# Other steps for the page batches of an attention stage, and another place for one product among the turned tiles

**Profile.** The page is one execution under the profiler, slowest core; times in us unless marked ns, Lnnn a source line. Parts: engine busy times, 40 slices in busy tenths (PEclk is TensorE's granted clock), DMA queues, the critical chain, the costliest instruction groups (busy, mean ns, idle before and its releaser), DMA issues. The chain is left out here.

```text
span 3485.6 us, 43298 instructions
## 1 busy us (share of the span) xinstructions
PE 3189.3 (92%) x13969; PEld 1733.3 (50%) x13969; DVE 1997.9 (57%) x3047; ACT 822.0 (24%) x1538; POOL 258.2 (7%) x482
## 2 busy tenths in 40 slices
PE   2999999999868979999989889999999999996998
PEld 0444444444433323333322357766776677663443
DVE  1788787788756747777857513443344334433324
ACT  1111111111124232232224023232323232322222
POOL 0000000000021211111111110000000000000000
PEclk8999999999979989999989889999999999997999
DMA  5566666666545655655554620000000000015463
GB/s 207 174 188 206 191 193 206 192 202 198 169 162 169 205 173 181 207 169 164 186 167 152 222 109 13 13 24 12 12 14 22 12 12 15 21 7 139 152 211 121
DMA packets 220824, 452.18 MB, mean 130 GB/s; under 512 B 37689, under 2 KB 61241, under 8 KB 219626
## 3 DMA queue, kind: packets, MB, share of 16 engines
q1 hardware_dynamic: 155850, 304.57, 28.1%
q0 software_dynamic: 26784, 88.63, 7.8%
q10 hardware_dynamic: 38032, 57.20, 4.9%
HBM read 394.32 MB, written 55.98 MB: 129 GB/s over the span
## 5 line engine op out<-in xcount | busy, mean ns | idle before, releaser
L524 PE MATMUL ep_PJ<-ep_w,ep_xT 128*128 128x512 f32 x1792 | 782.0, 595 | 10.4 <-ACT ep_xT L384 10.4
L524 PEld LDWEIGHTS ep_PJ<-ep_w,ep_xT 128*128 128x128 f32 x1792 | 337.6, 191 | 420.3 <-issue 413.9
L1932 PE MATMUL mb_B<-ml_w_zo,mp_xT 128*128 128x512 f32 x1024 | 446.4, 594 | 0.0
L445 DVE TENSOR_TENSOR ep_kpage<-ep_kpage,ep_q_bc 128x1024 f32<-128x1024 f32 x256 | 311.3, 1216 | 132.7 <-DMA ep_kpage<-in_cache_k_dram 132.7
L453 DVE TENSOR_REDUCE g_scores<-ep_kpage 128x1024 f32 (+1 forms) x256 | 311.4, 1216 | 11.5 <-DVE ep_kpage L445 3.4
L1184 DVE TENSOR_REDUCE g_after<-at_S 128x2 f32<-128x1024 f32 (+3 forms) x160 | 170.3, 1065 | 256.0 <-PE at_S L1339 146.8
L1932 PEld LDWEIGHTS mb_B<-ml_w_zo,mp_xT 128*128 128x128 f32 x1024 | 192.1, 190 | 230.2 <-issue 229.6
L1109 ACT ACTIVATE at_PT<-at_S,g_negc 128x512 f32<-128x512 f32 (+3 forms) x320 | 182.1, 620 | 516.4 <-PE at_S L1367 504.7
L1945 PE MATMUL mb_B<-mp_xT,kv_V_first 128*128 128x128 f32 x2048 | 252.5, 289 | 0.0
L1945 PEld LDWEIGHTS mb_B<-mp_xT,kv_V_first 128*128 128x128 f32 x2048 | 250.0, 206 | 0.0
L2448 PE MATMUL mb_B<-kv_V_first,ml_w_zo 128*128 128x512 f32 x512 | 222.5, 592 | 0.0
(11 more groups left out here) (499 smaller groups left out, 3671.6 us busy)
## 6 DMA issues: line engine op xcount, KB each, us to landing
ep_kpage<-in_cache_k_dram SPq DMA_DIRECT2D x512, 256.0 KB, 3.0
at_spage<-in_cache_v_dram SPq DMA_DIRECT2D x256, 256.0 KB, 3.7
at_vpage<-in_cache_v_dram POOLq DMA_DIRECT2D x256, 256.0 KB, 3.2
ep_w<-in_even_w_in_dram SPq DMA_DIRECT2D x8, 1796.0 KB, 22.8
ep_x<-in_x_prompt_dram SPq DMA_DIRECT2D x16, 512.0 KB
scratch_mix<-ep_mixed SPq DMA_DIRECT2D x16, 512.0 KB, 3.0
at_xh<-in_x_prompt_dram ACTq DMA_DIRECT2D x32, 256.0 KB, 3.4
at_stage<-scratch_mix POOLq DMA_DIRECT2D x32, 256.0 KB, 4.9
```

Source lines behind the costliest of these rows:

```text
L445: nc.vector.tensor_tensor(kpage[i][:], kpage[i][:], q_bc[r][:].unsqueeze(1).to_broadcast([P, 2, AW]), ALU.mult).then_inc(pr[i], 1)
L524: op = nc.tensor.matmul(BANK[name][:], xT[r][:, k, :], w[:, k, COL[name]:COL[name] + 512], start=k == 0, stop=k == KC - 1)
L1932: op = nc.tensor.matmul(B[banks[m]][:], xT[:, k, :], w_zo[:, k, col + 512 * m:col + 512 * m + 512], start=k == 0, stop=k == KC - 1)
```

**Old kernel.**

| What | Value |
|---|---|
| time, median of 3 runs | 3491.84 us (3488.9 to 3492.23) |
| the profiled execution's own time | 3487.19 us |
| its span in the profile | 3485.6 us |
| TensorE (PE) busy | 3189.3 us, 92% of the span |
| VectorE (DVE) busy | 1997.9 us, 57% |
| ScalarE (ACT) busy | 822.0 us, 24% |
| HBM traffic | 129 GB/s over the span |

**Reference program.**

```python
def fox_block(q, k, v, cq, ck, qpos, kpos):
    s = jnp.einsum('bqhd,bkhd->bhqk', q, k).astype(F32) * (q.shape[-1] ** -0.5)
    s = s + cq.swapaxes(1, 2)[:, :, :, None] - ck.swapaxes(1, 2)[:, :, None, :]
    s = jnp.where(kpos[None, :] <= qpos[:, None], s, -jnp.inf)
    p = jax.nn.softmax(s, axis=-1)
    return jnp.einsum('bhqk,bkhd->bqhd', p.astype(v.dtype), v)
# prompt: every query block of 128 against all keys up to it
# single tokens: k, v = the cached pages, kc[page_table] and vc[page_table], and the token's own
ya = att.reshape(B, L, A_WIDTH) * jax.nn.silu(za)
y = jnp.concatenate([ya, yb], -1) @ w_out
return (h + y).astype(h.dtype), (k, v, logf, vn)
```

**Patch.** The list of steps for the batches is made in another way. Before, a batch could stand only in a step without an output projection, and the steps were chosen by the middles of their estimated times. Now each batch takes the step, of all that are left, whose estimated end is nearest to an even distance, whether or not it holds a projection. And in the second step of a unit, the product of the sums (`z`) of the unit before is listed behind the step's other turned tiles, not ahead of them.

```diff
--- before.py
+++ after.py
@@ -852,27 +852,21 @@
                 return 7.2
             return slot2(i)[3] * 3.9 / 1000 + 0.3 + 1.2 * p1_at(i) + 7.1 * len(y_at[i]) + (strip_at[i] is not None)
 
-        spread = [pe_us(i) if i > 1 else 0.0 for i in range(STEPS)]
-        open_steps = [i for i in range(2, STEPS) if not y_at[i]]
-        strip_step, so_far, at = [], 0.0, 0
-        middle = []
+        ends, so_far = [], 0.0
         for i in range(STEPS):
-            middle.append(so_far + spread[i] / 2)
-            so_far += spread[i]
+            so_far += pe_us(i) + 1.06 * BATCHES / STEPS
+            ends.append(so_far)
+        apart = (ends[-1] - ends[1]) / BATCHES
+        strip_step = []
         for m in range(BATCHES):
-            want = (m + 0.5) * so_far / BATCHES
-            left = BATCHES - 1 - m
+            want = ends[1] + (m + 0.5) * apart
+            after = strip_step[-1] + 1 if m else 2
             if m and m % QUADS == 0:
-                copy = next(i for i in range(strip_step[-1] + 1, STEPS) if 3 <= i - first[unit_of[i]])
+                copy = next(i for i in range(after, STEPS) if 3 <= i - first[unit_of[i]])
                 copy_at[copy] = m // QUADS - 1
-                while open_steps[at] <= copy:
-                    at += 1
-            while len(open_steps) - 1 - at > left and abs(middle[open_steps[at + 1]] - want) <= abs(middle[open_steps[at]] - want):
-                at += 1
-            strip_step.append(open_steps[at])
-            strip_at[open_steps[at]] = m
-            at += 1
-
+                after = copy + 1
+            strip_step.append(min(range(after, STEPS), key=lambda i: abs(ends[i] - want)))
+            strip_at[strip_step[m]] = m
         copy_at[STEPS] = NB - SEQS - 1
 
         def vector_us(i):
@@ -897,8 +891,6 @@
             if i < STEPS:
                 u, j = slot2(i)[:2]
                 g, hp = u // HP, u % HP
-                if u and j == 1:
-                    here.append(("z", u - 1, 0))
                 events = [("q", u + 2, 0)] if u + 2 < UN else []
                 if hp == 0:
                     events = [("x", 4 * g + t, 0) for t in range(4)] + events
@@ -907,6 +899,8 @@
                 if hp >= 2:
                     events = events + [("x", 4 * g + 2 * hp - 4 + t, 1) for t in range(2)]
                 here += events[j * len(events) // count(u):(j + 1) * len(events) // count(u)]
+            if i < STEPS and u and j == 1:
+                here.append(("z", u - 1, 0))
             if i == STEPS:
                 here.append(("z", UN - 1, 0))
             if i - 1 in copy_at:
```

**After the run.** Faster: a run takes 1.1% less time than it did.

| What | Before | After |
|---|---|---|
| time, median | 3492.03 us (3488.9 to 3501.33, 4 runs) | 3454.93 us (3451.49 to 3459.18, 4 runs) |
| ratio to before, 95% interval | | 0.989 [0.9868, 0.9912] |
| the profiled execution's own time | 3487.19 us | 3454.79 us |
| its span | 3485.6 us | 3453.0 us |
| TensorE busy | 3189.3 us | 3176.4 us |

What follows compares the result with a forecast made beforehand. TensorE was taken to set the attention stage's pace, its largest wait being for page reloads. Savings of 33 + 6 + 2 less 6 taken back made 35 us, so 3457 us, range 3438 to 3483 us.

Steps and rivals of the forecast that it cites:

- the reload waits would largely go: Attention stage: most of TensorE's 40.8 us of waits for the one page buffer go, as projection steps take batches too.
- 8 us of waits left, 33 us saved: Attention stage: about 8 us of page waits stay where rounding to whole steps leaves two batches near each other.
- 6 us for the slow matmuls behind long waits: TensorE in the attention stage: long waits leave it slow; fewer of them were estimated to save 6 us.
- 2 us for placing the product of the sums last: Turned tiles: 7.9 us of waiting for the logarithm spared, but the product waits for a copy; 2 us counted.
- 6 us taken back by other waits: TensorE, more closely packed, meets VectorE's maxima more often (18.9 us of waits before); 6 us lost.
- the strongest way to the other side: New places closer in time than estimated, waits merely move, later reciprocal holds up scores: about 3500 us; chance of slower 0.05.

**Why the prediction was right, and which of its terms were off.**

The main cause of the measured 37 us (3492.03 to 3454.93 us, ratio 0.989 [0.9868, 0.9912]) is that TensorE waited less for the reload of the one buffer of four pages, 15.0 us in place of 40.8 us, and ran fewer matmuls at the lower of its two clock levels behind such waits, 12.9 us less busy time for the same instructions. The batches' new steps alone gave 3454.85 us, the whole gain; and in a kernel where these loads are halved (half the values left out) and double-buffered, so that nothing waits for them, old and new steps took the same time (ratios 0.9838 and 0.9842 to before).

- **That the reload waits would largely go, because batches may stand in projection steps: right.** With the same even-distance rule but projection steps closed to batches, 41.2 us of waits and nearly all of the time stayed (3483.87 us against 3489.43 us).
- **8 us of waits left, 33 us saved: too hopeful, because the reload's time is not fixed.** 15.0 us were left and 25.8 us saved. The prediction expected waits only where rounding to whole steps leaves two batches near each other; these gave 4.9 us (two batches 7.5 and 7.7 us behind the one before). The other 10.0 us fell on four batches 9.2 to 12.5 us behind the one before. The prediction had read from one reload that 9.0 us from start to start is enough; at these four the reload alone took 8.1 to 11.4 us, where its median over the stage was 6.6 us.
- **6 us for the slow matmuls behind long waits: half of what it was.** The busy time of TensorE fell by 12.9 us. The prediction showed only the batch itself, 1.91 us against 1.06 us, and gave no working for the 6 us, which is some seven such batches; but behind the wait of 4.90 us all the work from 1236 to 1240 us has a granted clock of 0.50 (1.2 GHz, the lower level), scores included. The Trainium skill, in "TensorE: Matmul & The Clock Gate", section "HAM oscillation — how this bites in real kernels", describes a kernel whose matmuls run slow after every wait for a DMA; the trace agrees, with 0.50 behind the waits of 4.90 and 3.54 us, and shows also a wait of 2.51 us with 1.00 behind it.
- **2 us for placing the product of the sums last: not seen in the whole change.** With the old batch steps this move alone gave 3 to 4 us (ratio 0.9989 [0.9979, 0.9998]), and no fall of idle time in the profile accounts for it. With the new steps it gave nothing: 3454.85 us with the product first, 3454.93 us with it last. The wait of 7.9 us for the logarithm became 7.9 us for copies. The prediction read that wait rightly for the most part, but 1.9 us of it was ScalarE standing until a projection's result was written, so that it could issue the next load into that buffer. Such a wait falls on whichever tile stands first: after the change, a copy waited for such a write while ScalarE stood idle for 4.84 us, and the product behind it waited 5.2 us.
- **6 us taken back by other waits: the sum came out by luck, the place was wrong.** Idle time fell by 19.7 us where the reload waits fell by 25.8 us, so 6.1 us came back. But the waits for VectorE's maxima, which the prediction named, grew only from 18.9 to 20.7 us. Another 1.6 us lie ahead of the stage, where the two kernels are the same. The largest growth was in turned tiles' waits for their own loads, from 17.8 to 21.8 us; some other waits fell.

In sum the profiled pair gives 25.8 + 12.9 - 6.1 = 32.6 us where 33 + 6 + 2 - 6 = 35 us were forecast. The mechanism was right, but that the total came so near is luck: two terms were off by 7 us each, in opposite directions. The outcome that the prediction named as the strongest way to the other side, the waits merely moving, did not come: summed by the tile that waits and the engine or load that it waits for, no other wait grew by more than some 4 us.

**What to carry to other kernels.**

Where one buffer is loaded again only after its use, the distance in time between two uses has to exceed the reload everywhere, not on average, and the longest reload, not one that was read. Long steps that are closed to such uses push them together behind; opening those steps was worth here the waits that it removed and the low clock behind them, and no more. A wait on the engine that sets the pace is dearer than its length: look at the granted clock behind it, and price all the work that runs there at half speed, not one instruction. If the memory can be found, loading ahead may be worth more than placement: two half-sized buffers with half the loads took off 55 us where the new places took off 37 us, though what full loads would give was not measured. The Trainium skill's "Trainium Kernel Development and Optimization", section "Best Practices", asks for double buffers so that loads overlap with work; the trace agrees, with no idle time left ahead of the batches.

**What the runs showed of the hardware that had not been expected.**

The time from the use of the buffer to the arrival of the next pages is not fixed. After the change it was 5.1 to 11.4 us (median 6.6 us). It had not been fixed before either: 5.4 to 13.0 us (median 6.4 us). The landing of one 256 KB page spread from 2.5 to 9.6 us after the change (median 3.9 us), and one batch had to wait although it came 12.5 us after the one before it (the first fields are start and length, us):

```profile
1156.62 1.06 PE L1389 MATMUL at_Z<-at_spage,g_scores 128*8 128x512 f32 x8
...
1169.15 1.06 PE L1389 MATMUL at_Z<-at_spage,g_scores 128*8 128x512 f32 x8 [1.35 <-DMA at_spage<-in_cache_v_dram]
```

With half of these loads left out, the landing took 2.5 to 5.8 us (median 2.9 us). In the kernel after, the ten longest of the 63 reloads (8.5 to 11.4 us) each overlapped at least three of VectorE's page loads, the ten shortest (5.1 to 5.7 us) at most two. But a longer reload also has more time to overlap others, so that other loads lengthened it is likely and not shown.
